# The rings of high and low weights begin 32 bytes further on in their partitions

## The chip, the cores and the metric

The kernel runs on one core of a Trainium2 chip. The metric is the time of one execution on the device in microseconds (us); the median of a few executions is given, and a profile comes from one execution. 1 us is 1000 ns.

## The reference

The reference is the forward pass of three layers on a sequence of 256 tokens in front of which 16 meta tokens are put (272 positions), all in float32. Layer one is a gated causal convolution mixer followed by a convolutional feed-forward block; layer two is a gated linear attention and an RWKV-7 recurrence, with a feed-forward block of its own; the third is a mixer of three branches (HGRN2, RG-LRU and SSD) under a gate. Cut to what matters here:

```
D_MODEL, D_FF, N_META, SEQ = 2048, 5632, 16, 256
h = concatenate([meta, x])                      # 272 positions x 2048
h = h + mixer_ab(rmsnorm(h), ab_w_in, ..., ab_w_out)
h = h + (silu(gate) * val) @ ffn_w_down[0]      # val, gate = causal conv of rmsnorm(h) @ ffn_w_up[0]
h = h + mixer_cd(rmsnorm(h), cd_w_in, ..., cd_w_out)
h = h + (silu(gate) * val) @ ffn_w_down[1]
...                                             # third layer: w_in_2, three branches, w_out_2, final norm
```

Nearly all of the arithmetic is the product of a weight matrix with the activations of at most 272 positions. The weights are some 550 MB and each is used once.

## The kernel before, in words

**Precision.** A product of float32 numbers is made from three matmuls on the type float32r. Each operand is split into a high part (the number rounded by a copy) and a low part (the number less its high part). The three matmuls are high weights by high activations, high weights by low activations, low weights by high activations (lines 356, 357 and 358 in the feed-forward phases, lines 440, 441 and 442 in the phases that are interleaved with the mixers). Each matmul has its own weight load of 128 x 128, so the order on TensorE is load, matmul, load, matmul, with one of the two w_hi loads repeated.

**The rings.** Weights come in parts of up to 8 tiles of 128 x 128: a part is 4096 bytes in each of the 128 partitions. SyncE loads a part from HBM into one of four buffers of `raw`. ScalarE copies it into one of four buffers of `w_hi` (`round_part`, line 318), VectorE subtracts and writes `w_lo` (`split_part`, line 324), and TensorE multiplies (`multiply_job` and `stream_tensor`). Three semaphores order this: `rounded`, `split` and `multiplied`. All phases, from the first projection to the last, go through these three rings with 1136 parts.

**The moving operands.** The activations stand in SBUF as `x_hi` and `x_lo` (16 tiles of 128 partitions, 320 floats, that is 1280 bytes, from one tile to the next), as `xm_hi` and `xm_lo` in the mixer of layer two (272 floats, 1088 bytes, from tile to tile), as `x2_hi` and `x2_lo` in layer three (256 floats, 1024 bytes; the trace calls them x_hi and x_lo too, as they overlay them), as `hid_hi` and `hid_lo` for the hidden activations of the feed-forward block (1280 bytes in layer one, 1024 in layer two), as `s_hi` and `s_lo` (1088 bytes) and `cat_hi` and `cat_lo` (1024 bytes) for outputs of the mixers.

**Where things stand in a partition.** `place` hands out offsets one after another, each rounded up to 64 bytes. The first offset is 16512 for this program. `raw` takes 16384 bytes, then come `w_hi` (16384), `w_lo` (16384) and the residual `h` (17408). `x_off` and the offset of `arena` are rounded up to a multiple of 1024 plus 320. So, taken modulo 256, the offsets are:

| buffer | offset modulo 256 |
|---|---|
| raw, w_hi, w_lo, every tile of them | 128 |
| x_hi, x_lo, x2_hi, x2_lo, hid_hi, hid_lo, cat_hi, cat_lo, every tile | 64 |
| xm_hi, xm_lo, tiles 0, 1, 2, 3, then again | 64, 128, 192, 0 |
| s_hi, s_lo, tiles 0, 1, 2, 3, then again | 128, 192, 0, 64 |

**The order of the phases**: the mixer of layer one to about 410 us, its feed-forward block to about 1207, the mixer of layer two from about 1214 to 1990, its feed-forward block from about 2006 to 2765, the third layer from about 2777 to the end. In the feed-forward block, phases `up` (16 tiles deep, two parts) and `down` (11 tiles: parts of 6 and 5) follow each other, as loops over `i` on every engine. In the mixers a hand-written thread order (`weave`) places other matmuls between those of the rings.

Of the kernel before, what the change touches and what calls it, by code (L numbers as in the profile page):

```python
# [171 lines left out]
def build(nc, a, out):  # L172

    ph = plan(a)
    at = [(nc.sbuf_base + 63) // 64 * 64]

    def place(name, shape, dt=F32, offset=None):
        size = 4
        for s in shape[1:]:
            size *= s  # L180
        if offset is None:
            offset = at[0]
            at[0] += (size + 63) // 64 * 64
        return nc.alloc_sbuf_tensor_at(name, shape, dt, offset=offset), offset


    raw, _ = place("raw", [P, RING, PART, P])
    w_hi, _ = place("w_hi", [P, SLOTS, PART, P], F32R)
    w_lo, _ = place("w_lo", [P, SLOTS, PART, P], F32R)
    h, _ = place("h", [P, DK, T])  # L190
    x_off = (at[0] + 1023) // 1024 * 1024 + 320
    at[0] = x_off + 8 * DK * X_W + 64
# [2500 lines left out]
```

How the kernel before makes its waits and increments, by code:

```python
    def meet(eng, name):  # L276
        eng.drain().then_inc(met, 1)
        eng.wait_ge(met, 4 * MEETINGS[name])
# [19 lines left out]
        def body(i):  # L299
            for v, (u, k0, kt) in enumerate(p.parts):
                j, w, src = p.base + v, p.jobs[u][1], p.jobs[u][2]
                if between is not None and v == RING:
                    between(sp)
                sp.wait_ge(split, i * n + (j + 1))
                settle(sp)
                sp.dma_start(raw[:, j % RING, 0:kt, 0:w], src(i)[:, k0:k0 + kt, :]).then_inc(loaded[j % RING], 16)
# [6 lines left out]
    def round_part(act, p, i, v, kt):  # L313
        j, n = p.base + v, len(p.parts)
        act.wait_ge(loaded[j % RING], i * (16 * n // RING) + 16 * (j // RING + 1))
        act.wait_ge(multiplied, i * n + (j + 1))
        nc.scalar.activation(w_hi[:, j % SLOTS, 0:kt], raw[:, j % RING, 0:kt], ACT.Copy).then_inc(rounded, 1)
# [1 line left out]
    def split_part(dve, p, i, v, kt):  # L320
        j = p.base + v
        dve.wait_ge(rounded, i * len(p.parts) + (j + 1))
        nc.vector.tensor_tensor(w_lo[:, j % SLOTS, 0:kt], raw[:, j % RING, 0:kt],
                                w_hi[:, j % SLOTS, 0:kt].bitcast(F32), ALU.subtract).then_inc(split, 1)
# [18 lines left out]
    def result_ready(eng, p, i, u):  # L344
        eng.wait_ge(multiplied, i * len(p.parts) + (p.base + p.last[u] + 1 + SLOTS))
# [23 lines left out]
    def bank_free(pe, name, i, u):  # L370
        first, per = results[name]
        pe.wait_ge(drained[bank(name, u)], i * (per // 2) + ((first + u) // 2 + 1))
# [1997 lines left out]
    def start_tensor(pe):  # L2371
        pe.wait_ge(masks_made, 1)
```

## Time and profile before

| what | us |
|---|---|
| median of 3 executions | 3685.83 |
| lowest and highest | 3680.5, 3687.53 |
| span of the profiled execution | 3687.5 |
| that execution's own time | 3687.53, the highest of the three: nothing lies around the span |
| TensorE matmul busy | 3532.4 (96%) |
| TensorE weight load busy | 3448.8 (94%) |
| VectorE busy | 2301.7 (62%) |
| ScalarE busy | 1826.3 (50%) |
| HBM traffic | 561.77 MB, mean 152 GB/s |

TensorE works on several matmuls at a time, so the duration of one (about 285 ns) is more than twice the distance from one start to the next. The distance, here called the pitch, is what adds up to time. It is read from the starts in the timeline or, over a long stretch, from the count of instructions in a window. That count takes in the two that were already running when the window opened, so 2 are subtracted.

### The profile page before, as it was taken

The numbers are of one execution on the slowest core, as the hardware profiler recorded it, in microseconds if no ns is written. First come the engines' busy times: TensorE is split into PE (matmuls) and PEld (weight loads), VectorE is DVE, ScalarE is ACT, GpSimd is POOL, SyncE is SP. The second block draws the span as 40 slices with busy tenths as digits, with TensorE's granted clock in tenths as the row PEclk, the third lists the DMA queues.
The fourth block names the chain that finished last, engine by engine and source line by source line (L and its number), as shares of the span: only waits on it lengthen the run. The fifth ranks groups of instructions, "written<-read, shape, count | busy, mean of one in ns | idle before, by whom it ended". The sixth has DMA issues, their size and how long they took to land.

```text
span 3687.5 us, 76273 instructions
## 1 busy us (share of the span) xinstructions
PE 3532.4 (96%) x29380; PEld 3448.8 (94%) x29380; DVE 2301.7 (62%) x3322; ACT 1826.3 (50%) x2585; POOL 247.6 (7%) x328
## 2 busy tenths in 40 slices
PE   8989899999999898999898999999998999999998
PEld 7989899999999898888888999999997999999998
DVE  5987666556665634666655666566657658656554
ACT  4655555444444534444434555444444455475443
POOL 2751100000001000000003000000000000000000
PEclk9999999999999999999999999999999999999999
DMA  5555566566656543222125665666564665556664
GB/s 158 164 145 164 148 175 174 172 186 181 175 167 173 161 127 108 64 57 54 53 81 149 182 182 173 195 182 182 173 183 120 164 165 147 161 156 185 187 185 135
DMA packets 1103743, 561.77 MB, mean 152 GB/s; under 512 B 23043, under 2 KB 1101461, under 8 KB 1103525
## 3 DMA queue, kind: packets, MB, share of 16 engines
q1 hardware_dynamic: 1102309, 554.58, 53.6%
q8 instruction: 143, 2.34, 0.3%
q0 software_dynamic: 624, 2.13, 0.2%
q10 hardware_dynamic: 608, 2.23, 0.2%
q14 instruction: 59, 0.48, 0.0%
HBM read 556.77 MB, written 2.10 MB: 152 GB/s over the span
## 4 chain that ended last, share of the span: by engine, by line
issue 92%; POOLq 7%; PE 0%; DVE 0%; POOL 0%; ACT 0%; DMA 0%; DVEq 0%; ACTq 0%
POOLq L828 4%; POOLq L485 1%; POOLq L2496 0%; PE ps L499 0%; DVE arena L530 0%; POOLq L2569 0%; POOLq L2572 0%; DVE ps L526 0%; POOLq L488 0%; PE ps L2470 0%; POOLq L486 0%; POOL arena L487 0%; PE ps L494 0%; ACT L511 0%; POOLq L483 0%
## 5 line engine op out<-in xcount | busy, mean ns | idle before, releaser
L324 DVE TENSOR_TENSOR w_lo<-raw,w_hi 128x1024 fp32r<-128x1024 f32 (+1 forms) x1136 | 1348.4, 1197 | 838.7 <-ACT w_hi L318 831.7
L318 ACT ACTIVATE w_hi<-raw 128x1024 fp32r<-128x1024 f32 (+1 forms) x1136 | 1142.2, 1015 | 590.4 <-PE ps L358 346.3
L356 PE MATMUL ps<-x_hi,w_hi 128*128 128x272 f32 (+1 forms) x2816 | 804.8, 286 | 17.9 <-DVE x_lo L524 17.9
L357 PE MATMUL ps<-x_lo,w_hi 128*128 128x272 f32 (+1 forms) x2816 | 804.1, 286 | 0.0
L358 PE MATMUL ps<-x_hi,w_lo 128*128 128x272 f32 (+1 forms) x2816 | 804.0, 286 | 0.0
L440 PE MATMUL ps<-x_hi,w_hi 128*128 128x256 f32 (+1 forms) x2640 | 755.0, 286 | 40.3 <-DVE w_lo L324 21.7
L441 PE MATMUL ps<-x_lo,w_hi 128*128 128x256 f32 (+1 forms) x2640 | 747.0, 283 | 0.0
L442 PE MATMUL ps<-x_hi,w_lo 128*128 128x256 f32 (+1 forms) x2640 | 746.7, 283 | 0.0
L356 PEld LDWEIGHTS ps<-x_hi,w_hi 128*128 128x128 f32 x2816 | 535.7, 190 | 19.1 <-issue 18.9
L440 PEld LDWEIGHTS ps<-x_hi,w_hi 128*128 128x128 f32 x2640 | 497.4, 188 | 49.4 <-issue 25.4
L357 PEld LDWEIGHTS ps<-x_lo,w_hi 128*128 128x128 f32 x2816 | 535.9, 190 | 0.0
L358 PEld LDWEIGHTS ps<-x_hi,w_lo 128*128 128x128 f32 x2816 | 535.7, 190 | 0.0
L441 PEld LDWEIGHTS ps<-x_lo,w_hi 128*128 128x128 f32 x2640 | 500.7, 190 | 0.7
L442 PEld LDWEIGHTS ps<-x_hi,w_lo 128*128 128x128 f32 x2640 | 499.4, 189 | 0.7
L356 PE MATMUL ps<-hid_hi,w_hi 128*128 128x272 f32 (+1 forms) x1408 | 399.7, 284 | 0.0
L357 PE MATMUL ps<-hid_lo,w_hi 128*128 128x272 f32 (+1 forms) x1408 | 399.5, 284 | 0.0
L358 PE MATMUL ps<-hid_hi,w_lo 128*128 128x272 f32 (+1 forms) x1408 | 399.5, 284 | 0.0
L440 PE MATMUL ps<-xm_hi,w_hi 128*128 128x272 f32 (+2 forms) x1072 | 326.5, 305 | 14.8 <-DVE xm_lo L524 8.6
L442 PE MATMUL ps<-xm_hi,w_lo 128*128 128x272 f32 (+2 forms) x1072 | 311.4, 290 | 0.0
L441 PE MATMUL ps<-xm_lo,w_hi 128*128 128x272 f32 (+2 forms) x1072 | 311.0, 290 | 0.0
L596 DVE SCALAR_TENSOR_TENSOR arena<-ps,vec,arena 128x271 f32<-128x271 f32 (+1 forms) x352 | 173.1, 492 | 186.2 <-ACT arena L563 155.5
L356 PEld LDWEIGHTS ps<-hid_hi,w_hi 128*128 128x128 f32 x1408 | 266.2, 189 | 0.3 <-issue 0.2
(512 smaller groups left out, 4794.4 us busy)
## 6 DMA issues: line engine op xcount, KB each, us to landing
raw<-ffn_w_up SPq DMA_DIRECT2D x352, 512.0 KB, 4.6
raw<-w_in SPq DMA_DIRECT2D x232, 512.0 KB, 3.8
raw<-cd_w_in SPq DMA_DIRECT2D x100, 512.0 KB, 3.8
raw<-ffn_w_down SPq DMA_DIRECT2D x128, 384.0 KB, 3.4
raw<-ab_w_in SPq DMA_DIRECT2D x80, 512.0 KB, 3.9
raw<-ffn_w_down SPq DMA_DIRECT2D x128, 320.0 KB, 3.3
raw<-w_out SPq DMA_DIRECT2D x48, 512.0 KB, 4.1
raw<-ab_w_out SPq DMA_DIRECT2D x32, 512.0 KB, 4.0
```

Source lines behind the costliest of these rows:

```text
L318: nc.scalar.activation(w_hi[:, j % SLOTS, 0:kt], raw[:, j % RING, 0:kt], ACT.Copy).then_inc(rounded, 1)
L324: nc.vector.tensor_tensor(w_lo[:, j % SLOTS, 0:kt], raw[:, j % RING, 0:kt], w_hi[:, j % SLOTS, 0:kt].bitcast(F32), ALU.subtract).then_inc( ...
L356: nc.tensor.matmul(acc, w_hi[:, j % SLOTS, k, 0:w], mh, start=first, stop=False)
L357: nc.tensor.matmul(acc, w_hi[:, j % SLOTS, k, 0:w], ml, start=False, stop=False)
L358: last = nc.tensor.matmul(acc, w_lo[:, j % SLOTS, k, 0:w], mh, start=False, stop=end)
L440: nc.tensor.matmul(acc, w_hi[:, j % SLOTS, k, 0:w], mh, start=(k0 + k == 0), stop=False)
L441: nc.tensor.matmul(acc, w_hi[:, j % SLOTS, k, 0:w], ml, start=False, stop=False)
L442: last = nc.tensor.matmul(acc, w_lo[:, j % SLOTS, k, 0:w], mh, start=False, stop=(k0 + k == kt - 1))
L485: pool.drain()
L596: mm = nc.vector.scalar_tensor_tensor(out=dst[:, s, back:w], in0=acc[:, 0:w - back], scalar=ffn_tap(layer, f, 2 - back, is_gate, i, s), in ...
L828: pool.drain()
```

## The change

`w_hi` and `w_lo` begin 32 bytes later in every partition; `raw` does not move. A second step of 32 bytes behind `w_lo` puts what follows back on a multiple of 64, so that `h` begins 64 bytes later; `x_off` and everything behind it are rounded to 1024 and stay where they were. Modulo 256 the rings of high and low weights stand at 160 in place of 128, `h` has moved by 64, and all moving operands are unmoved. No instruction, wait, size or order is changed.

```diff
     raw, _ = place("raw", [P, RING, PART, P])
+    at[0] += 32
     w_hi, _ = place("w_hi", [P, SLOTS, PART, P], F32R)
     w_lo, _ = place("w_lo", [P, SLOTS, PART, P], F32R)
+    at[0] += 32
     h, _ = place("h", [P, DK, T])
```

## Rows read from the trace of the kernel before

**Rows 1.** The page: busy us of each engine; granted TensorE clock in 40 slices.
```profile
PE 3532.4 (96%) x29380; PEld 3448.8 (94%) x29380; DVE 2301.7 (62%) x3322; ACT 1826.3 (50%) x2585; POOL 247.6 (7%) x328
PEclk9999999999999999999999999999999999999999
```

**Rows 2.** The page: the chain that ended last, by engine.
```profile
issue 92%; POOLq 7%; PE 0%; DVE 0%; POOL 0%; ACT 0%; DMA 0%; DVEq 0%; ACTq 0%
```

**Rows 3.** Groups by form: count | busy us, mean ns | idle before.
```profile
L356 PE MATMUL ps<-x_hi,w_hi 128*128 128x272 f32 x1408 | 404.3, 287 | 9.6 <-DVE x_lo L524 9.6
L356 PE MATMUL ps<-x_hi,w_hi 128*128 128x258 f32 x1408 | 400.5, 284 | 8.3 <-DVE x_lo L524 8.3
L356 PE MATMUL ps<-hid_hi,w_hi 128*128 128x272 f32 x704 | 201.8, 287 | 0.0
L356 PE MATMUL ps<-hid_hi,w_hi 128*128 128x256 f32 x704 | 198.0, 281 | 0.0
L441 PE MATMUL ps<-x_lo,w_hi 128*128 128x256 f32 x1856 | 519.8, 280 | 0.0
L440 PE MATMUL ps<-x_hi,w_hi 128*128 128x272 f32 x768 | 224.4, 292 | 25.0 <-DVE w_lo L324 17.5 <-DVE x_lo L2418 7.5
L440 PE MATMUL ps<-cat_hi,w_hi 128*128 128x256 f32 x384 | 108.2, 282 | 0.6 <-DVE arena L1824 0.6
L440 PE MATMUL ps<-xm_hi,w_hi 128*128 128x272 f32 x800 | 244.8, 306 | 1.0 <-DVE w_lo L324 1.0
L440 PE MATMUL ps<-s_hi,w_hi 128*128 128x272 f32 x128 | 37.5, 293 | 0.5 <-issue 0.5
```

**Rows 4.** Windows, PE alone: length, busy us (matmuls), granted clock, DMA share, GB/s.
```profile
500.00:600.00 100.00, 100.00 (x813) 1.00 0.64 179
682.00:819.00 137.00, 137.00 (x1113) 1.00 0.63 183
1262.00:1284.00 22.00, 22.00 (x177) 1.00 0.68 188
2392.00:2640.00 248.00, 248.00 (x2069) 1.00 0.62 176
```

**Rows 5.** Sources in windows: count, duration ns min/median/max, first and last start.
```profile
L357 PE MATMUL ps<-x_lo,w_hi x109: 285/288/288, 519.8 to 559.8; 128*128 128x272 f32 x109
L441 PE MATMUL ps<-xm_lo,w_hi x59: 282/290/292, 1262.0 to 1284.0; 128*128 128x272 f32 x59
L441 PE MATMUL ps<-x_lo,w_hi x41: 276/276/281, 2892.8 to 2906.9; 128*128 128x256 f32 x41
L441 PE MATMUL ps<-x_lo,w_hi x30: 281/281/281, 3404.0 to 3419.9; 128*128 128x256 f32 x30
```

**Rows 6.** Timeline, PE, 2632 to 2649 us: start us, duration us, instruction.
```profile
2632.63 0.28 PE L356 MATMUL ps<-hid_hi,w_hi 128*128 128x256 f32 x1
...
2635.91 0.28 PE L358 MATMUL ps<-hid_hi,w_lo 128*128 128x256 f32 x1
...
2641.94 0.28 PE L356 MATMUL ps<-hid_hi,w_hi 128*128 128x256 f32 x1
...
2648.88 0.28 PE L358 MATMUL ps<-hid_hi,w_lo 128*128 128x256 f32 x1
```

**Rows 7.** Timeline, PE, at the start of the first feed-forward block.
```profile
419.21 0.43 PE L357 MATMUL ps<-x_lo,w_hi 128*128 128x272 f32 x1
...
421.47 0.43 PE L358 MATMUL ps<-x_hi,w_lo 128*128 128x272 f32 x1
```

**Rows 8.** Timeline, PE: sixteen matmuls of 128 columns merged.
```profile
3066.52 1.95 PE L2281 MATMUL ps<-arena 128*128 128x128 f32 x16
```

**Rows 9.** Groups by form on VectorE and ScalarE; the wait of TensorE for VectorE.
```profile
L324 DVE TENSOR_TENSOR w_lo<-raw,w_hi 128x1024 fp32r<-128x1024 f32 x976 | 1208.7, 1249 | 708.7 <-ACT w_hi L318 702.8 <-issue 0.2
L318 ACT ACTIVATE w_hi<-raw 128x1024 fp32r<-128x1024 f32 x976 | 1019.0, 1053 | 471.5 <-PE ps L442 234.8 <-PE ps L358 230.6 <-DMA raw<-w_in 3.1
PE ps L440 <- DVE w_lo L324: 22.7, 25, 1.7
```

## The prediction

> **What bounds the kernel now.** I read the page's busy times first. TensorE's matmuls fill 96% of the span, its weight loads 94%, VectorE 62%, ScalarE 50% [rows 1]. [...] The chain of waits says the same: 92% of it is "issue", time in which TensorE waits for nothing that the profile shows [rows 2]. So the time is the number of matmuls times their pitch, the distance from start to start, and a change without new instructions or waits must act through the pitch.
>
> Then I read the pitch by stage. In the window 500 to 600 us (x_hi, 272 columns) there are 813 - 2 = 811 matmuls: 100 / 811 = 123.3 ns. In 682 to 819 (mostly hid_hi, 272 columns) it is 137 / 1111 = 123.3 ns. In 2392 to 2640 (258 columns in nearly all) it is 248 / 2067 = 120.0 ns [rows 4].
>
> [...]
>
> [...]
>
> **Does the pitch depend on addresses?** [...]
>
> First, xm_hi: same instruction, same 272 columns, same ring. In 1262 to 1284 us there are 175 matmuls, 22 / 175 = 125.7 ns against 123.3 [rows 4]. What differs is that the tiles of xm_hi are 1088 bytes apart and so stand at 64, 128, 192 and 0 modulo 256 in turn, while those of x_hi all stand at 64. The durations show it too: 282 to 292 ns in the one, 285 or 288 in the other [rows 5]. So the place of the moving stream relative to the weights, which stand at 128 always, is worth at least 2.4 ns on average.
>
> Second, the same buffers can lock into two pitches. In the last phase of the second feed-forward block 29 pitches take 2635.91 - 2632.63 = 3.28 us, 113.1 ns; a few us later, with the same code and operands behind a turn of the loop, 59 take 2648.88 - 2641.94 = 6.94 us, 117.6 ns [rows 6]. In the third layer durations are 276 ns in one stretch and 281 in another [rows 5], and the mean over its 1856 matmuls of line 441, 280 [rows 3], says that about a fifth to a quarter run at the low pitch.
>
> [...]
>
> [...] Before, the distance is 64 - 128 = 192 modulo 256 for most matmuls; after the change it is 160.
>
> **The change, part by part.**
>
> *Instructions, DMAs, waits:* none added, removed or moved. Transfers land in raw, which stays. They cost nothing.
>
> *The ring's writers and readers on ScalarE and VectorE.* A full part takes 1053 ns in the copy and 1249 ns in the subtraction [rows 9], 2302 in line, while TensorE takes 24 x 123.3 = 2959 ns for it (24 x 113.3 = 2720 at the lowest pitch seen). VectorE now reads raw at 128 and w_hi at 160. If the 32 bytes slowed or sped these two by a tenth, 230 ns, the cover of at least 418 ns would still hold. Where it does not hold, TensorE waits 22.7 us in all for w_lo [rows 9]; a tenth of the subtraction, 0.12 us on 25 waits, is 3 us either way. I take 0. h moves by 64 bytes; its operations are short and mostly off the path: 0.
>
> *The pitch.* Matmuls whose moving tiles all stand at one phase: 3 x (1408 + 1408 + 704 + 704 + 1856 + 768 + 384) = 3 x 7232 = 21,696 [rows 3], the factor 3 for the three lines of a product. Those of xm_hi and s_hi (3 x 928 with 272 columns [rows 3]) run through all phases anyway; moving the ring only renames the phases for them: 0.
>
> What does a quarter-step of the 128-byte kind do to the 21,696? No row has a distance that is not a multiple of 64, so it is bounded. From below: the lowest excess over the columns' own time that any row shows is 113.3 - 106.7 = 6.6 ns [rows 6]. With that excess everywhere, 272 columns go from 123.3 to 119.9 (3 x 2880 = 8640 matmuls, 29 us), 258 from 120.0 to 114.1 (4224, 25 us), 256 from 117.7 to 113.3 in the share that is not there yet (2112 + 1152 + 0.77 x 5568 = 7551, 33 us): -87 us. From above: four phases average 125.7 and one of them is 123.3, so the other three average 126.5, and that is +3.2 ns on 21,696: +69 us. One phase alone may lie above that average, so I let the end be +80.
>
> Between these ends I take half of the way from the present phase to the mean of the phases: (125.7 - 123.3) / 2 = 1.2 ns. The reason: the present distance is better than the average of its neighbours 64 bytes away, and 32 bytes is half a step towards one of them. 1.2 ns x 21,696 = 26 us. The profiled execution's own time is 3687.5, so 3713.5; it was 1.7 above the median, so 3712.
>
> [...]
>
> **The rivals.**
>
> *Faster: the streams meet less, or lock at the low pitch.* Every distance in the trace is a multiple of 64; one between them can be better than all of them. [...] Half of the lower bound, -44 us, gives 3642. It decides as soon as the mean pitch of the 21,696 falls by more than 0.34 ns (7.4 us).
>
> *No change: only blocks of 64 bytes or more count, or only the moving operand's own place does.* The phases seen differ by 64 bytes; if a ring tile that starts at 160 behaves like one at 128, or if the streams' phase is set by time alone, the pitch stays. For it: two locks at equal addresses show that time matters as well. Against: a tile of 512 bytes that begins at 32 modulo 64 touches nine blocks of 64 in place of eight. It gives 3686.
>
> *Slower by more: every tile lands in the worst phase.* That is the upper end of the forecast's own mechanism, 3766.
>
> **How the numbers follow.** 0.2% (7.4 us) is about what a measurement of this kernel can tell from no change. Slower has 0.48, faster 0.36, the same 0.16. [...] Of the faster case I leave out what lies below two thirds of its bound, -58 us, and of the slower one what lies above +72: 3628 to 3758, some 0.2 outside. Within the likeliest case alone the range is 3694 to 3766.
>
> **What would show it.** Right: in the window 500 to 600 us fewer than 811 matmuls (803 at +1.2 ns), durations other than the pair 285 and 288, and the window 1262 to 1284 still near 175, with VectorE's 1249 and ScalarE's 1053 within a few per cent. Faster: more than 811, and in the third layer 276 ns the rule. No change: all counts and durations as before. Wrong in kind: if the pitches are as before and the time still moves, it came through w_lo waits of TensorE, which are 22.7 us now; or if VectorE's subtraction goes beyond some 1670 ns, where its cover ends.

## The result

The changed kernel takes 3693.97 us (median of 18 executions, 3688.55 to 3704.72), the kernel before 3678.24 us (median of 18, 3666.2 to 3698.53). The ratio is 1.004, with a 95% interval of 1.0026 to 1.0053: slower by 15.7 us or 0.4%. The direction was forecast and the time lies in the forecast's range (3628 to 3758 us), but the forecast time, 3712 us, is 33.8 us above this median of the kernel before, where the kernel moved by 15.7. Of the 33.8, some 26 us are the forecast change, and 7.6 us are the difference between the median of 3 executions that it started from (3685.83) and that of 18.

Two things are to be seen in the times alone. The median rises, and the spread falls, from 32 us to 16 us; the kernel before reaches 3666 us, the changed one never goes below 3688.

**The profile after.** Windows of TensorE in the changed kernel; the columns are those of [rows 4], with the stretch, busy us, matmuls, granted clock, DMA share and GB/s.

```profile
500.00:600.00 100.00, 100.00 (x813) 1.00 0.62 177
682.00:819.00 137.00, 137.00 (x1113) 1.00 0.63 183
1262.00:1284.00 22.00, 22.00 (x178) 1.00 0.71 192
2392.00:2640.00 248.00, 248.00 (x2069) 1.00 0.61 177
2660.00:2740.00 80.00, 80.00 (x677) 1.00 0.64 185
3380.00:3480.00 100.00, 100.00 (x836) 1.00 0.66 180
```

The first two and the fourth answer to [rows 4] and are the same to the single matmul: 813, 1113 and 2069. These stretches of 272 and of 258 columns have not moved at all. (The fourth lies in the second of two phases of 258 columns; the first is in the table below.) The third has one more matmul (178 against 177): xm_hi got a little faster, as the table below shows better than one matmul can. The last two are the 256-column stretches, the down projection of the second feed-forward block and layer three. The kernel before has there:

```profile
2660.00:2740.00 80.00, 80.00 (x682) 1.00 0.63 185
3380.00:3480.00 100.00, 100.00 (x851) 1.00 0.68 186
```

After subtracting 2: 80 / 680 = 117.6 ns became 80 / 675 = 118.5, and 100 / 849 = 117.8 became 100 / 834 = 119.9 (this last window has waits in it too, so its quotient lies above the pitch itself). Groups by form in the changed kernel say the same in durations:

```profile
L443 PE MATMUL ps<-x_lo,w_hi 128*128 128x256 f32 x1856 | 522.1, 281 | 0.0
L358 PE MATMUL ps<-x_hi,w_hi 128*128 128x272 f32 x1408 | 402.1, 286 | 9.7 <-DVE x_lo L526 9.7
L358 PE MATMUL ps<-x_hi,w_hi 128*128 128x258 f32 x1408 | 398.7, 283 | 9.3 <-DVE x_lo L526 9.3
L326 DVE TENSOR_TENSOR w_lo<-raw,w_hi 128x1024 fp32r<-128x1024 f32 x976 | 1208.9, 1249 | 717.8 <-ACT w_hi L320 711.9 <-issue 0.2
L320 ACT ACTIVATE w_hi<-raw 128x1024 fp32r<-128x1024 f32 x976 | 1022.6, 1057 | 474.9 <-PE ps L444 240.3 <-PE ps L360 228.8 <-DMA raw<-ffn_w_down 2.6
```

The first line was 519.8 us, mean 280 ns [rows 3], and is 522.1, 281. Durations of the next two fell by 1 ns each (287 to 286, 284 to 283) without any change of the counts above, so a duration is a weak witness here; the count in a window is the strong one. VectorE's subtraction is 1249 ns as before and ScalarE's copy 1057 against 1053 [rows 9].

To weigh the groups I took all starts of ring matmuls from each trace and the mean distance of neighbours inside a part, without those over 160 ns (waits and the lower clock). Each column is one profiled execution. "Steady" groups have every tile at one distance from the ring; xm and s change it from tile to tile.

| group (matmuls) | before, ns | after, ns | worth, us |
|---|---|---|---|
| x, 272 columns, steady (6528) | 123.4 | 123.5 | +1.0 |
| hid, 272, steady (2112) | 123.4 | 123.4 | 0 |
| x, 258, steady (4224) | 120.3 | 120.0 | -1.5 |
| hid, 256, steady (2112) | 117.7 | 118.6 | +2.0 |
| x2, 256, steady (5616) | 116.6 | 118.6 | +11.0 |
| cat, 256, steady (1152) | 117.8 | 119.6 | +2.1 |
| xm, 272, changing (2448) | 125.9 | 125.3 | -1.5 |
| s, 272, changing (384) | 126.0 | 125.3 | -0.3 |
| xm, 258, changing (768) | 119.9 | 119.8 | 0 |
| sum, before rounding | | | +12.7 |

The two profiled executions differ by 15.5 us (spans 3687.5 and 3703.0). The pitches give 12.7. The clock records of the traces show 113.8 us at the lower level, granted clock 0.50, before and 125.2 after; about half of such time is lost (a pitch of 226 ns [rows 7] in place of 123.4), so some 5.7 us more. A second execution of the kernel before had 123.8 us (below), so I put this down to the single execution and not to the change. It leaves -2.9 us to all else together. TensorE's wait for w_lo went from 22.7 [rows 9] to 22.2 us:

```profile
PE ps L442 <- DVE w_lo L326: 22.2, 25, 1.8
```

### The profile page after: what moved, and what is told of

Read it like the earlier page. It is cut to its first block, busy times and chain, and to the rows that moved or that the text cites. A ratio compares the mean times of both kernels' runs of the same rounds, so it can differ in the third digit from the quotient of the medians.

```text
span 3703.0 us, 76273 instructions
## 1 busy us (share of the span) xinstructions
PE 3548.2 (96%) x29380; PEld 3464.4 (94%) x29380; DVE 2302.2 (62%) x3322; ACT 1830.8 (49%) x2585; POOL 248.0 (7%) x328
## 4 chain that ended last, share of the span: by engine, by line
issue 92%; POOLq 7%; PE 0%; POOL 0%; DVE 0%; ACT 0%; DMA 0%; DVEq 0%; ACTq 0%
POOLq L830 4%; POOLq L487 1%; POOLq L2498 0%; PE ps L501 0%; DVE arena L532 0%; POOLq L2571 0%; POOLq L2574 0%; PE ps L2472 0%; DVE ps L528 0%; POOLq L490 0%; POOLq L488 0%; POOL arena L489 0%; PE ps L496 0%; ACT L513 0%; POOLq L485 0%
```

## The experiments

All are made from the kernel before. "Distance" is the offset of the moving tile less that of the weight tile, modulo 256: 192 before, 160 in the changed kernel. Steps are multiples of 32; finer ones were not tried. Ratios are against executions of the kernel before on the same chip.

### Is it the distance, or the ring's own start?

The first kernel moves x_off and the arena back and leaves the rings; what stands behind x stays where it was:

```diff
-    x_off = (at[0] + 1023) // 1024 * 1024 + 320
-    at[0] = x_off + 8 * DK * X_W + 64
+    x_off = (at[0] + 1023) // 1024 * 1024 + 288
+    at[0] = x_off + 8 * DK * X_W + 96
...
-    at[0] = (at[0] + 703) // 1024 * 1024 + 320
+    at[0] = (at[0] + 703) // 1024 * 1024 + 288
```

> Rings where the kernel before has them; instead x_hi and all that overlays it, and the arena, begin 32 bytes earlier (288 in place of 320 modulo 1024), so the distance moving less weights is 160 modulo 256, as in the changed kernel. Theory A (only the distance counts): pitches as in the changed kernel: 123.5 ns for 272 columns, 120.0 for 258, 118.6 to 119.6 for 256 columns in place of 116.6 to 117.8, time 1.004 of before. Theory B (it is the ring's own start off a multiple of 64 that costs): pitches and time as before, 1.000.

The second has the edit of the changed kernel, and 352 in place of 320 (with + 32 in place of + 64 behind x) in those lines, so both streams begin 32 bytes on.

> Rings 32 bytes on as in the changed kernel, and the moving operands and the arena 32 bytes on too, so the distance is 192 again, but both streams start off a multiple of 64. Theory A (distance): pitches as before, 256 columns at 113.3 or 117.8, time 1.000. Theory B (own start): at least the 0.4% of the changed kernel, 1.004 or more.

Measured: 1.0025 (1.0002 to 1.0048) for the first, 0.9991 (0.9958 to 1.0024) for the second. Windows of the first and then of the second:

```profile
2660.00:2740.00 80.00, 80.00 (x677) 1.00 0.63 184
3380.00:3480.00 100.00, 100.00 (x845) 1.00 0.68 185
```

```profile
2660.00:2740.00 80.00, 80.00 (x681) 1.00 0.64 188
3380.00:3480.00 100.00, 100.00 (x851) 1.00 0.69 187
```

677 is the count of the changed kernel, 681 and 851 are those of before (682, 851). In pitches, the first kernel has 123.4 (x, 272 columns), 120.0 (x, 258), 118.6 (hid, 256), 118.4 (x2), and xm at 125.2; the second 123.4 (hid, 272), 117.7 (hid, 256), 115.5 (x2), and xm at 125.9. These follow the distance and not the ring's own start: theory A. The residual h, which the changed kernel also moves by 64 bytes, stays in the first kernel, and the effect is there; it moves in the second, and the effect is not. So h is not it, and neither is the place of raw relative to the rings, which the first kernel leaves alone. Two pitches of the second kernel are off: x with 272 columns at 123.95 ns in place of 123.4, as its first phase ran at 126.7 from 45 to 185 us and at 123.5 from there, and x with 258 columns at 120.9 in place of 120.3. Neither comes from the start of a stream: a kernel with x of layer one unmoved (e11, below) has the first too, and the kernel before, in a second execution, has the other. In the window 60 to 160 us, 272 columns, the kernel before has 813 matmuls and the second kernel 792:

```profile
60.00:160.00 100.00, 100.00 (x813) 1.00 0.60 171
60.00:160.00 100.00, 100.00 (x792) 1.00 0.59 169
```

Each is the dearer of two locks, that is, of two pitches at which the same code with the same addresses can run, as in [rows 6].

### The whole sweep

One line for each, `at[0] += N` ahead of w_hi (and where N is odd in units of 32, `at[0] += 32` behind w_lo).

> Rings 64 bytes on (192 modulo 256): distance 128 for x_hi, hid, cat. My forecast's mechanism (the present distance is the best of the four, the mean is 125.7): 272 columns at 126 to 127.5 ns, time 1.015 to 1.03. Rival (only distances off a multiple of 64 differ, or 128 and 192 are alike): 1.000. The averages of xm_hi and s_hi, which run through all phases, stay at 126.0 in either case.

> Rings 128 bytes on (0 modulo 256): distance 64. If the period is 128 bytes, everything as before, 1.000 and 256 columns at 113.3 or 117.8. If the period is 256, another pitch, and the sum of three for xm_hi tells which tiles are slow: by the xm_hi tiles before, distance 64 is no slower than 192, so 1.000 is the expectation of both, and a pitch of 272 columns off 123.3 would show that constant distances behave otherwise than passing ones.

> Rings 96 bytes on: distance 96 modulo 256. Distance theory with period 256: any pitch is open, but between its neighbours 64 (272 columns at 126.7, 258 at 118.7, 256 at 113.3 or 117.8) and 128 (126.7, 121.1, 118.9); xm_hi at 125.3 ns, since its tiles then run through the same four odd distances as in the changed kernel. Rival, that odd distances (off a multiple of 64) all behave alike: 123.4, 120.0 and 118.6 as in the changed kernel.

> Rings 160 bytes on: distance 32 modulo 256. As for 96: by the distance theory a constant pitch of its own, with xm_hi at 125.3 ns; by the rival (odd distances alike) 123.4, 120.0 and 118.6 ns.

> Rings 192 bytes on: distance 0 modulo 256. If 0 and 128 are the bad ones, as the tiles of xm_hi suggested (sums of three matmuls 382 and 381 ns there, 375 and 374 at 64 and 192): 272 columns at 126.7 ns or more, time 1.01 or more. xm_hi stays at 125.9.

> Rings 224 bytes on: distance 224 modulo 256, the other half step from the present 192. If the pitch falls smoothly from 192 towards this side, as it rises towards 160 for 256 columns, then below 117.7 there and a time below 1.0; if 192 is the best of all, 1.004 or more. xm_hi at 125.3.

Measured, with the pitches of one profile each:

| distance | hid, 272 | x, 258 | hid, 256 | x2, 256 | xm, 272 | ratio (95% interval) |
|---|---|---|---|---|---|---|
| 0 (e7) | 125.3 | 120.8 | 120.0 | 119.9 | 125.9 | 1.0109 (0.9945 to 1.0273) |
| 32 (e6) | 125.7 | 120.0 | 117.2 | 116.9 | 125.3 | 1.0036 (1.0001 to 1.0071) |
| 64 (e4) | 126.7 | 118.7 | 115.6 | 117.7 | 126.0 | 1.0056 (1.0031 to 1.0081) |
| 96 (e5) | 126.7 | 120.1 | 120.1 | 120.0 | 125.2 | 1.0117 (0.9951 to 1.0282) |
| 128 (e3) | 126.7 | 121.1 | 118.7 | 119.0 | 125.9 | 1.0115 (1.0078 to 1.0151) |
| 160 (changed) | 123.4 | 120.0 | 118.6 | 118.6 | 125.3 | 1.004 (1.0026 to 1.0053) |
| 192 (before) | 123.4 | 120.3 | 117.7 | 116.6 | 125.9 | 1 |
| 224 (e8) | 125.3 | 120.0 | 118.3 | 118.3 | 125.3 | 1.0051 (1.0011 to 1.0091) |

The windows behind it, of rings 64, 96, 128, 160, 192 and 224 bytes on, in that order:

```profile
500.00:600.00 100.00, 100.00 (x791) 1.00 0.59 168
2392.00:2640.00 248.00, 248.00 (x2034) 1.00 0.64 184
3380.00:3480.00 100.00, 100.00 (x845) 1.00 0.72 192
```

```profile
500.00:600.00 100.00, 100.00 (x791) 1.00 0.59 168
3380.00:3480.00 100.00, 100.00 (x835) 1.00 0.71 195
```

```profile
500.00:600.00 100.00, 100.00 (x791) 1.00 0.59 168
2392.00:2640.00 248.00, 248.00 (x2093) 1.00 0.64 184
3380.00:3480.00 100.00, 100.00 (x851) 1.00 0.69 187
```

```profile
500.00:600.00 100.00, 100.00 (x797) 1.00 0.59 168
3380.00:3480.00 100.00, 100.00 (x860) 1.00 0.69 190
```

```profile
500.00:600.00 100.00, 100.00 (x800) 1.00 0.59 168
3380.00:3480.00 100.00, 100.00 (x836) 1.00 0.70 191
```

```profile
500.00:600.00 100.00, 100.00 (x800) 1.00 0.59 168
3380.00:3480.00 100.00, 100.00 (x847) 1.00 0.67 185
```

In 500 to 600 us (272 columns) the count is 813 before and after, and 791 to 800 at all six other distances: 123.3 against 125.3 to 126.7 ns. In 2392 to 2640 (258 columns) 2069, 2034 and 2093. In 3380 to 3480 (256 columns) 835 to 860. So the columns of a matmul decide which distance is good: in these profiles 272 want 160 or 192, 258 want 64, 256 want 32 or 192 (or 64, for some). No distance is best for all, and none in the sweep beats the kernel before. e5 and e7 have two executions each, and their intervals take in 1; their pitches are the evidence, not their times.

Some cells are means over two locks and can come out otherwise in another execution. At distance 64, hid with 256 columns has 62 of its 128 parts near 113.3 ns and the rest near 117.7 in e4; a later kernel with the same distance has 2 parts near 113.3, and there half of the parts of x with 258 columns ran near 119 and half near 122. At the odd multiples of 32 the 258 columns have one pitch: every part of every such profile is within 0.5 ns of 120.

What I had expected was half right. e3 has the 126.7 ns, and at 1.0115 less than the 1.015 I gave as a lower end. e4 should have been as before and was not: 126.7 ns at distance 64, where the sums of three for xm_hi had put 64 and 192 alike (375 and 374 ns). A tile passed on the way from one distance to the next does not show what a steady stream at that distance does. The average over a cycle of four does carry over: xm is 125.9 or 126.0 at every multiple of 64, where the mean of the four steady pitches is (125.3 + 126.7 + 126.7 + 123.4) / 4 = 125.5, and 125.2 or 125.3 at every odd multiple of 32, where it is (125.7 + 126.7 + 123.4 + 125.3) / 4 = 125.3. e7 was expected at 126.7 or more and has 125.3; e8 has 1.0051, as the second branch said (1.004 or more), though its interval begins at 1.0011; the rival of e5 and e6 (odd multiples of 32 are alike) falls with 126.7 and 125.7 against 123.4.

### One of the three loads alone

```diff
     w_hi, _ = place("w_hi", [P, SLOTS, PART, P], F32R)
+    at[0] += 32
     w_lo, _ = place("w_lo", [P, SLOTS, PART, P], F32R)
+    at[0] += 32
```

> Only w_lo begins 32 bytes on (distance 160), w_hi stays (192). One of three loads is moved. If each load meets the stream on its own, a third of the changed kernel's effect: 256 columns at 117.0 to 118.1 ns, time about 1.001. If the cheap lock at 113.3 ns needs all three at one distance, it is gone here too: 256 columns at 117.5 ns or more throughout, time 1.003 or more.

Measured: 1.0078 (1.0052 to 1.0104), nearly twice the whole change. Two windows:

```profile
500.00:600.00 100.00, 100.00 (x799) 1.00 0.58 168
2392.00:2640.00 248.00, 248.00 (x2052) 1.00 0.64 184
```

799 - 2 in 100 us are 125.5 ns for 272 columns, where both distances in use, 160 and 192, have 123.3 when they stand alone; 258 columns are at 122.6 ns over both phases (here 248 / 2050 = 121.0). The first expectation, a third of the effect, falls: the effects of the three loads do not add up. The second holds in its numbers: no part of 256 columns runs below 115 ns, hid is at 118.8, x2 at 118.3 and cat at 118.0, and the time is above 1.003. It foresaw nothing at 272 and 258 columns, where most of the loss is: some 2.2 and 2.3 ns. Two rings at different distances from the same moving tile cost by themselves. That is not what xm and s pay: there both rings have the same distance at every tile, it changes from tile to tile, and their pitch is within 0.4 ns of the mean of the steady ones (above).

### The kernel before once more: two pitches for the same code

> The kernel before, unchanged, profiled once more. Theory: its executions spread over 3666 to 3715 us because in the phases of 256 columns the same code locks at 113.3 or at 117.8 ns, by how the streams happen to be phased after each wait. Then this profile has 123.4 ns at 272 and 120.3 at 258 columns as before to 0.1, but another mean than 116.6 ns for the x_hi matmuls of layer three, somewhere from 113.5 to 117.8. Rival: the spread comes from the clock alone; then 116.6 again to 0.1 and another mean granted clock.

Measured: 3690.96 us, one execution. x with 272 columns stayed at 123.4. x2 ran at 115.5 ns in place of 116.6 (worth -6.1 us) and cat at 117.1 in place of 117.8; x with 258 columns at 120.9 in place of 120.3 (+2.5 us), which I had said would stay. So locks exist at 258 columns too:

```profile
2392.00:2640.00 248.00, 248.00 (x2055) 1.00 0.61 177
500.00:600.00 100.00, 100.00 (x813) 1.00 0.62 179
```

2055 here, 2069 in [rows 4], and 813 in both. But the clock counts too: 123.8 us at the lower level against 113.8, worth 5 us, and this execution was the slower one in spite of its cheaper pitches. The rival is half true. Whether the way the streams are phased after a wait chooses the lock, this profile does not show. Over all profiles of this study the time at the lower level is 98 to 133 us. If one kernel can show that whole range, which its pairs of profiles here do not (4 to 10 us apart), the clock alone would be worth 17 us between two executions, by half of the difference.

### Only the 256-column operands moved, and only they put back

The arena holds hid of layer one too, so its 272 columns go along; by the sweep, 160 and 192 are alike for them (123.4). The kernel e13 has the edit of the changed kernel and moves x2, cat, hid and s along with the rings; e14 has the rings as before and these operands 32 bytes back.

```diff
-    x2_hi, _ = place("x2_hi", [P, DK, SEQ], F32R, x_off)
-    x2_lo, _ = place("x2_lo", [P, DK, SEQ], F32R, x_off + 4 * DK * SEQ)
-    spare, _ = place("spare", [P, 2048], F32, x_off + 8 * DK * SEQ)
+    x2_hi, _ = place("x2_hi", [P, DK, SEQ], F32R, x_off + 32)
+    x2_lo, _ = place("x2_lo", [P, DK, SEQ], F32R, x_off + 4 * DK * SEQ + 32)
+    spare, _ = place("spare", [P, 2048], F32, x_off + 8 * DK * SEQ + 32)
...
-    at[0] = (at[0] + 703) // 1024 * 1024 + 320
+    at[0] = (at[0] + 703) // 1024 * 1024 + 352
```

(e14: `- 32` and 288; in both the low part of one branch's cat, which stands in `spare`, goes along.)

> Rings 32 bytes on as in the changed kernel; x2_hi, x2_lo, spare and the arena (hid, cat, s) 32 bytes on as well. Every product of 256 columns is at distance 192 again; x_hi and xm_hi of layers one and two stay at the new distance. If the 256-column products carry the loss: their pitches as before (117.7 in the down projection, 114 to 117 in layer three) and the time of before, 1.000, with the lower end of the times back near 3666. If the rest carries it: 1.003 or more.

> Rings where the kernel before has them; x2_hi, x2_lo, spare and the arena begin 32 bytes earlier. Every product of 256 columns is at distance 160, x_hi and xm_hi stay at 192. If the 256-column products carry the loss: 118.6 ns in the down projection, 118.4 to 118.6 for x2, ratio 1.003 to 1.005, no execution below 3685. If the rest carries it: 1.000.

Measured: e13 0.9948 (0.992 to 0.9977), times from 3657.16 to 3688.57; e14 1.0035 (1.0013 to 1.0057), all twelve between 3695.94 and 3702.87. e14 answers the question: with only these operands at 160 the loss of the changed kernel is there, and the executions below 3690 us are gone. Its pitches are 118.6, 118.3 and 118.5 ns for hid, x2 and cat. The 272-column groups of x, hid and xm are those of before; x with 258 columns, unmoved, ran at 120.8 (the dearer lock), and s, which went along with the arena, at 125.3. e13 confirms it from the other side, and came out faster than expected. I ran it again beside the changed kernel:

> The same kernel as in e13, again, in another set of rounds. If the gain is real: ratio 0.993 to 0.998, with 120.0 ns at 258 columns (distance 160 has one pitch there, where 192 has 120.0, 120.7 or 121.0) and 125.2 for xm_hi in place of 125.9. If it was the draw: 0.998 to 1.002.

> The changed kernel in the same rounds. 1.003 to 1.005, and above e15 by the loss of its 256-column products: 118.6 in place of 115.5 to 117.7 ns on 8880 matmuls, 10 to 27 us, 0.3 to 0.7%.

Measured side by side: e15 0.998 (0.9962 to 0.9998), median 3676.28, times from 3660.79 to 3685.27; e16 1.0025 (1.0004 to 1.0045), median 3696.49, times from 3691.68 to 3703.68. The times of the two do not overlap: putting back the 256-column operands is worth 20 us, 0.55%. Against the kernel before, the version with them put back is faster in both sets, by 0.5% in one and 0.2% in the other, where the interval only just misses 1 (0.9998). Windows of e13, then of e15, of one and the same kernel:

```profile
2660.00:2740.00 80.00, 80.00 (x681) 1.00 0.63 184
3380.00:3480.00 100.00, 100.00 (x852) 1.00 0.68 185
```

```profile
2660.00:2740.00 80.00, 80.00 (x709) 1.00 0.65 191
3380.00:3480.00 100.00, 100.00 (x852) 1.00 0.69 189
L359 PE MATMUL ps<-hid_lo,w_hi 128*128 128x256 f32 x704 | 194.3, 276 | 0.0
```

681 matmuls in one execution, 709 in the other: 117.8 and 113.2 ns for the down projection, in the same program. The duration mean of 276 ns over all 704 matmuls of line 359 says that e15 stayed in the cheap lock through both down projections, where e13 and before [rows 3] have 281.

### Places by stage

Both kernels leave rings and layer one alone. x1_hi and x1_lo are new names for the activations of the second feed-forward block, 128 bytes ahead of x_off; hid of that block goes 128 bytes on: distance 64 for both. e12 also puts x2 160 bytes back, distance 32.

```diff
+    x1_hi, _ = place("x1_hi", [P, DK, X_W], F32R, x_off - 128)
+    x1_lo, _ = place("x1_lo", [P, DK, X_W], F32R, x_off + 4 * DK * X_W - 128)
...
+    hid_hi = [place(f"hid_hi{n}", [P, FH, w], F32R, arena_off + 128 * n)[0] for n, w in enumerate(HID_W)]
+    hid_lo = [place(f"hid_lo{n}", [P, FH, w], F32R, arena_off + 128 * n + 4 * FH * w)[0] for n, w in enumerate(HID_W)]
...
```

The rest of the diff gives x1_hi and x1_lo to the three places that write and read these activations.

> Rings as before. The activations of the second feed-forward block get places of their own at distance 64: x1_hi and x1_lo begin 128 bytes before x_off, hid_hi and hid_lo of that block 128 bytes behind the arena's start. By the sweep: 258 columns at 118.7 in place of 120.3 ns (4224 matmuls, -7 us), the down projection at 115.6 in place of 117.7 (2112, -4.5 us), all else as before: about 3669, ratio 0.997. Rival: a buffer's place matters through ScalarE and VectorE or through its neighbours too; then the pitches don't follow the sweep.

> As the kernel with places by stage, and x2_hi and x2_lo of the third layer begin 160 bytes before x_off, distance 32, where the sweep had 116.9 ns with no second lock. Expected: layer three at 116.9 +- 0.2 for the x2 matmuls in each profile, the median as with places by stage (within 0.2%), and a narrower spread of times than the kernel before has. Rival: cat stays at 192, and the change of distance between jobs breaks the steady pitch: 117.8 or more, 1.001 above the other.

Measured: e11 0.9992 (0.9971 to 1.0013), e12 1.0005 (0.9988 to 1.0022): neither can be told from no change. The times of e12 spread over 18.5 us, as expected less than those of the kernel before beside it (33.5 us). The profile of e11 has what was expected of the pitches (258 columns 118.9, hid 115.6), that of e12 has not, with the same places: 120.5 and 117.7. Sources in a window of e12, line 443 from 3404 us on:

```profile
L443 PE MATMUL ps<-x_lo,w_hi x31: 277/280/282, 3404.0 to 3419.9; 128*128 128x256 f32 x31
L443 PE MATMUL ps<-cat_lo,w_hi x16: 275/276/285, 3404.3 to 3415.0; 128*128 128x256 f32 x16
```

x2 at 277 to 282 ns is near what the sweep had for distance 32 (117.2 ns in this profile, 116.9 there), and cat, untouched at 192, fell to 276 ns, the cheap lock (114.3 ns in place of 117.8; 46 of its 48 parts, where the other profiles with cat at 192 have 0 to 8). Nothing was done to cat; x2, which runs before it, was moved. Why cat ran in the cheap lock here, this one profile does not show. As a gain these two kernels failed: what one profile shows of a pitch in a place with two locks is no promise for the median.

## Why the prediction was right or wrong

**What bounds the kernel: right.** The time is the number of matmuls times their pitch, and no other part moved by much: of the 15.5 us between the two profiles 12.7 are pitch, the rest clock and waits.

**"Does the pitch depend on addresses?": right, and now shown.** The prediction read 2.4 ns from the place of the moving stream relative to the weights. e1 and e2 show that the distance counts and not where either stream stands (hid with 256 columns at 118.6 ns in e1, where the rings stay, and at 117.7 in e2, where they move along), and the eight steps that a period of 128 bytes is too short (at 64 and 192, 126.7 against 123.4 ns). By what means the distance acts, no run here shows. The kernel cannot be told from before when both streams move together (e2, 0.9991).

**The step that failed is the one headed "The pitch": 1.2 ns on all 21,696 steady matmuls, 26 us.** Three assumptions went into it, and the runs replace each.

First, that one number holds for all column counts. It is +0.1 ns for the 8640 of 272 columns (1 us), -0.4 for the 4224 of 258 (-1.5 us), and 15.1 us / 8880 = +1.7 for those of 256. The term should have been 15 us on the 256-column matmuls and nearly nothing on the others. The counts of three windows, 813, 1113 and 2069, tell a reader of both profiles this at once. They are also where the prediction's own sign for being right, 803 in place of 811 matmuls in 500 to 600 us, did not come: there the kernel did what the case "no change" said.

Second, that 160 lies half way between 192 and the mean of the phases. That was an interpolation in a quantity that does not interpolate: 123.4, 123.4, then 126.7 at the next step of 32.

Third, that xm_hi's mean over four passing phases (125.7 in the window) stands for the mean of four steady ones. For 272 columns this one held: the steady mean is 125.5. But it says nothing of 256 columns, where steady pitches run from 115.6 to 120 ns and where the kernel before itself had two, 113.3 and 117.7 (as in [rows 6]).

**The range's lower end** is added up from an excess over "the columns' own time", 113.3 - 106.7 = 6.6 ns. No run shows that term: no part of 256 columns runs at 106.7 ns. What the traces show is the pitch at granted clock 0.50: 226.7 ns for 272 columns, 215.0 for 258 and 213.3 for 256 (of the last, twelve pitches in the kernel before, from 2818.34 to 2820.90 us, take 2.56 us). Half of each, 113.3, 107.5 and 106.7, is an estimate from these of what the columns alone would take at 1.00. At 1.00 the cheapest steady pitch of any profile is 113.3 ns with 256 columns (the cheap lock), 118.7 with 258 and 123.3 with 272; the bound of -87 us had put 258 at 114.1 and 272 at 119.9.

**The direction was partly luck.** The reason given for "slower" was that the present distance is better than the mean of the four, and it was read from matmuls of 272 columns. Those did not move (123.4 and 123.5), and the 258 columns got slightly faster; the loss came in the group for which the prediction had no row at another distance.

**"The passing phases are only renamed": nearly.** It holds for every multiple of 64 (125.9 to 126.0) and not for a half step: 125.3, worth -1.8 us in all.

**ScalarE, VectorE, h and the w_lo waits at 0: right.** 1053 to 1057 ns and 1249 to 1249; the wait 22.7 to 22.2 us; h excluded by e1 and e2. One small term is off beside them: the prediction took the profiled execution's time to be its span, 3687.5, while in every later run the time is 1.7 us above the span (3704.72 and 3703.0 for the changed kernel).

**The faster rival** had its price from the cheap lock, and the lock was the right thing to look at, with the sign reversed: the shift did not bring it, it took it away. Of the rival's two conditions this is the one that a trace shows; that "the streams meet less" is one that no run looks into. Of the 408 parts of 256 columns, those with a mean pitch below 115 ns are 64, 131, 133, 126 and 238 in the five profiles at distance 192 (before, e9, e2, e13, e15) and none in the four at 160 (changed, e1, e14, e16). The spread of the times goes with it: 12 us for e16 beside 24 for e15, 7 for e14 beside 31 for e13. That the lost lock is the cause of the smaller spread is argued from this, not shown. The prediction read from its own rows that about a fifth to a quarter of layer three ran at the low pitch, and let a change of that share count only for the faster case; 4.5 ns on a fifth to a quarter of its 5568 matmuls is 5 to 6 us, over a third of the loss.

**The rival "no change" falls:** with equal instructions, the place alone moves the time by up to 1.15% (e3). It does so at granted clock 1.00 alone. At 0.50 (from 419 to 421.5 us) ten pitches before [rows 7] take 226 ns each, and nine after take (422.14 - 420.10) / 9 = 0.227 us:

```profile
420.10 0.43 PE L359 MATMUL ps<-x_lo,w_hi 128*128 128x272 f32 x1
...
422.14 0.43 PE L359 MATMUL ps<-x_lo,w_hi 128*128 128x272 f32 x1
```

In the eight profiles of the sweep, one for each distance, the mean pitch of x with 272 columns at 0.50 is 226.7 ns every time (21 to 47 pitches in each); at 1.00 it is 123.4 to 126.7 ns by the place.

**What stays open.** Why a given column count likes a given distance, what chooses the lock, and why two rings at different distances cost 2.2 ns when a distance that changes from tile to tile costs at most 0.4, is not settled. So is the 0.3% between the two measurements of the same version (0.9948 and 0.998).

## What to carry to other kernels

Where matmuls at granted clock 1.00 run back to back with a weight load for each, compare the pitch with half of the pitch that the same matmuls have at 0.50 (here half of 226.7 ns for 272 columns, of 213.3 for 256). The excess over this estimate was 6.6 to 14 ns in the sweep, and a part of it, up to 3.3 ns at 272 columns and up to 6.7 at 256, hangs on the relative place of the moving and the stationary operand and on the lock; a step of 32 bytes moved a pitch by as much as 3.3 ns. (What the weight load takes of it no run shows. The matmuls of 128 columns in [rows 8] start every 112 ns, but their operands are plain float32, and such matmuls take longer for a column than those of the rings: with 256 columns they start every 216 ns at 1.00 (line 2266), with 128 every 213 at 0.50 (line 2470).) Sweep the distance over 256 bytes for every column count by itself, keep the tiles of an operand at one distance (strides that are multiples of 256, as 1280 and 1024 are here) so that all can stand at the good one, do not let w_hi and w_lo stand at two (one run, e10), and move both buffers together when something has to move. Do not expect much: the best version here gained 0.2 to 0.5%. Judge by matmul counts in windows of one column count and by many executions, since a stream with two locks can show either of them in a single profile.

## What the runs showed of the hardware that I had not expected

- The same program with the same addresses runs one stretch at 113.3 or at 117.7 ns per matmul of 256 columns, from execution to execution (e13 and e15: 681 and 709 matmuls in the same 80 us), and at 272 columns at 126.7 in place of 123.4 ns from 45 to 185 us in e2 and in e11 (their first phases are 125.4 and 125.6 in the mean); 126.7 is also the steady pitch of distances 64, 96 and 128.
- At distance 160 no part of 256 columns ran below 115 ns in four profiles. Its parts run at 117 to 121 ns, and the means, 118.1 to 119.6, are above both locks of distance 192. A steady loss came with a steadier time: 3695.94 to 3702.87 us over twelve executions of e14, where 23 of the kernel before beside it ranged over 50 us (3669.34 to 3719.73).
- Two weight buffers at two distances cost more (1.0078) than both at the worse one (1.004).
- In the one profile in which x2 alone of layer three was moved (e12), cat, which was not touched, ran at 114.3 ns in place of 117.1 to 117.8.
